# Final RMS norm of a hybrid attention and conv-MLP block on eight cores: sums of squares by token, a diagonal spread of the factors, and first taps of two steps on ScalarE

## What was changed

- The last two output tiles (6 and 7) get a bank each (`y_ps` has five banks now, the fifth being the one that `turn_ps` used), and adds and squares follow `Y_PARTS`: three pairs and two single tiles.
- The sums of squares are taken by token (`token_squares`): the squares are the stationary operand, one column of ones the moving one, so a matmul has one column and gives 128 sums, one on each partition. Two of them for each added pair and for each of the last two tiles, ten in all.
- Mean, epsilon and root are one ScalarE instruction on 128x2 (`root_tok`), with the constant `eps` as bias. VectorE takes the reciprocal of 128x2, multiplies it into two identity matrices (`token_diag`), and one matmul of ones with that spreads the factors over all partitions (`factor_ps`, in PSUM), from where VectorE's multiplies read them.
- GpSimd keeps its three adds of squares and loses its multiply. VectorE makes all four, in the order 0, 2, 3, 1, and so are the stores.
- ScalarE makes the gains of tiles 0 to 3 alone, tiles 2 and 3 behind the root; VectorE those of tiles 4 to 7, each as soon as its square is done, ahead of the reciprocal.
- ScalarE makes the first taps of step 19 too, not only of step 20. The Sqrt on one column, with its table load, stands behind the last `hid_hi`.

```diff
 CAT_ORDER = [0, 1, 2, 4, 5, 6, 7, 3]
-GAIN_ORDER = [0, 3, 1, 2]
-STORE_ORDER = [0, 1, 3, 2]
+Y_PARTS = [(0, 2), (2, 4), (4, 6), (6, 7), (7, 8)]
+Y_ORDER = [0, 2, 3, 1]
 AHEAD = 6
...
 KEY_SLOTS, KEY_RAW = 10, 4
+ACT_TAPS = FT - 2
 EARLY_ITEMS = 5
...
         ident_r, mask_r = sb("ident_r", [P, P], F32R), sb("mask_r", [P, P], F32R)
+        eps = sb("eps", [P, 1])
         ones, minus, tri = sb("ones", [P, P]), sb("minus", [P, P]), sb("tri", [P, P])
         token_diag = sb("token_diag", [P, 2 * P])
+        root_tok = sb("root_tok", [P, 2])
         rstd_tok = sb("rstd_tok", [P, TILES])
...
         score_ps, max_ps, o_ps = [bank[2], bank[0], bank[1]], [bank[4], bank[5], bank[7]], [bank[3], bank[6]]
-        map_ps, out_ps, up_ps, y_ps = bank[4:6], bank[0:3], [bank[2], bank[0], bank[1]], bank[3:7]
+        map_ps, out_ps, up_ps, y_ps = bank[4:6], bank[0:3], [bank[2], bank[0], bank[1]], bank[3:8]
+        root_ps, factor_ps = bank[0], bank[1]
...
             return 1 + (m - 1) % 3 if m else 0
+        def y_sums(k0, k1):
+            b, c0 = (k0 // 2, k0 % 2 * OWN) if k0 < KT - 1 else (KT // 2, 0)
+            return y_ps[b][:, c0:c0 + (k1 - k0) * OWN]
...
                 load_weights(i)
-            for m in STORE_ORDER:
-                if m == KT // 2 - 1:
-                    sp.wait_ge(y_normed_last, 1)
-                else:
-                    sp.wait_ge(y_normed, m + 1)
+            for n, m in enumerate(Y_ORDER):
+                sp.wait_ge(y_normed, n + 1)
                 sp.dma_start(out[:, 2 * m:2 * m + 2, :], h2[:, 2 * m:2 * m + 2, HALO:QN]).then_inc(y_stored[m], 16)
...
-            pool.wait_ge(rstdf, 1)
-            pool.wait_ge(y_gained, 2 * (GAIN_ORDER.index(KT // 2 - 1) + 1))
-            y = h2[:, KT - 2:KT, HALO:QN]
-            factors = rstd[:, 0:OWN].rearrange("p (e c) -> p e c", e=1).to_broadcast([P, 2, OWN])
-            nc.gpsimd.tensor_tensor(y, y, factors, ALU.mult).then_inc(y_normed_last, 1)
         @block.scalar
...
                         first_tap(j, w)
+                elif j == ACT_TAPS:
+                    first_tap(j, 0)
                 act.wait_ge(conv_done[0], j + 1)
                 nc.scalar.activation(cv[0][s][:, :], cv[0][s][:, :], ACT.Silu).then_inc(silu_done, 1)
-                if j == FT - 1:
-                    act.wait_ge(rstd2, 1)
-                    nc.scalar.activation(gate8[:, 0, 0:1], ones[:, 0:1], ACT.Sqrt)
+                if j == ACT_TAPS:
+                    first_tap(j, 1)
                 for i in ahead[1:]:
...
                 nc.scalar.activation(hid[s].hi[:, :], cv[1][s][:, :], ACT.Copy).then_inc(hid_hi, 1)
+            act.wait_ge(rstd2, 1)
+            nc.scalar.activation(gate8[:, 0, 0:1], ones[:, 0:1], ACT.Sqrt)
             def gains(m):
...
-            for m in range(KT // 2):
-                act.wait_ge(y_added, m + 1)
-                nc.scalar.activation(sqf[:, 2 * m:2 * m + 2, :], h2[:, 2 * m:2 * m + 2, HALO:QN], ACT.Square) \
-                    .then_inc(sqf_done, 1)
-            for m in GAIN_ORDER[:2]:
-                gains(m)
-            act.wait_ge(meanf, 1)
-            nc.scalar.activation(rstd[:, 0:OWN], rstd[:, 0:OWN], ACT.Sqrt).then_inc(rootf, 1)
-            for m in GAIN_ORDER[2:]:
-                gains(m)
+            for n, (k0, k1) in enumerate(Y_PARTS):
+                act.wait_ge(y_added, n + 1)
+                nc.scalar.activation(sqf[:, k0:k1, :], h2[:, k0:k1, HALO:QN], ACT.Square).then_inc(sqf_done, 1)
+            gains(0)
+            act.wait_ge(statf_done, 1)
+            nc.scalar.activation(root_tok[:, :], root_ps[:, 0:2], ACT.Sqrt, scale=1.0 / D, bias=eps[:, :]) \
+                .then_inc(rootf, 1)
+            gains(1)
...
                 u, to, t = 2 * j + w, cv[w][j % 2], taps(j, w)
-                if j == FT - 1:
-                    dve.wait_ge(tap_set, w + 1)
+                if j >= ACT_TAPS:
+                    dve.wait_ge(tap_set, u - 2 * ACT_TAPS + 1)
                 else:
...
                         .then_inc(tap_done, 1)
-                taps_before = 2 * u - (w if j == FT - 1 else -1)
+                taps_before = 2 * u if j < ACT_TAPS else u + 2 * ACT_TAPS - 1
                 for tap in (1, 0):
-                    if tap == 0 or j < FT - 1:
-                        dve.wait_ge(tap_done, taps_before + 1 - tap)
+                    if tap == 0 or j < ACT_TAPS:
+                        dve.wait_ge(tap_done, taps_before + 2 - tap)
                     nc.vector.scalar_tensor_tensor(to[:, :], up[w][:, tap:OWN + tap], t[tap], to[:, :], ALU.mult,
...
             hidden_lo(FT - 1)
-            for m in range(KT // 2):
-                dve.wait_ge(y_done, 2 * m + 2)
-                y = h2[:, 2 * m:2 * m + 2, HALO:QN]
-                nc.vector.tensor_tensor(y, y_ps[m][:, :].rearrange("p (e c) -> p e c", e=2), y, ALU.add) \
+            for n, (k0, k1) in enumerate(Y_PARTS):
+                dve.wait_ge(y_done, k1)
+                y = h2[:, k0:k1, HALO:QN]
+                nc.vector.tensor_tensor(y, y_sums(k0, k1).rearrange("p (e c) -> p e c", e=k1 - k0), y, ALU.add) \
                     .then_inc(y_added, 1)
-            dve.wait_ge(statf_done, 1)
-            nc.vector.tensor_scalar(rstd[:, 0:OWN], turn_ps[:, 0:OWN], 1.0 / D, EPS, ALU.mult, ALU.add).then_inc(meanf, 1)
+            for k in range(4, KT):
+                dve.wait_ge(sqf_done, 3 + max(0, k - 5))
+                y = h2[:, k, HALO:QN]
+                nc.vector.tensor_scalar(y, y, const("gf", k), None, ALU.mult).then_inc(y_gained_late, 1)
             dve.wait_ge(rootf, 1)
-            nc.vector.reciprocal(rstd[:, 0:OWN], rstd[:, 0:OWN]).then_inc(rstdf, 1)
+            nc.vector.reciprocal(root_tok[:, :], root_tok[:, :]).then_inc(rstdf, 1)
             dve.wait_ge(rstdf, 1)
-            factors_f = rstd[:, 0:OWN].rearrange("p (e c) -> p e c", e=1).to_broadcast([P, 2, OWN])
-            for m in range(KT // 2 - 1):
-                dve.wait_ge(y_gained, 2 * (GAIN_ORDER.index(m) + 1))
+            nc.vector.tensor_tensor(token_diag[:, :].rearrange("p (t c) -> p t c", t=2),
+                                    ident[:, :].rearrange("p (t c) -> p t c", t=1).to_broadcast([P, 2, P]),
+                                    root_tok[:, :].rearrange("p (t c) -> p t c", c=1).to_broadcast([P, 2, P]),
+                                    ALU.mult).then_inc(diagf_done, 1)
+            dve.wait_ge(spreadf_done, 1)
+            factors_f = factor_ps[:, 0:OWN].rearrange("p (e c) -> p e c", e=1).to_broadcast([P, 2, OWN])
+            for m in Y_ORDER:
+                if m < 2:
+                    dve.wait_ge(y_gained, 2 * m + 2)
+                else:
+                    dve.wait_ge(y_gained_late, 2 * m - 2)
                 y = h2[:, 2 * m:2 * m + 2, HALO:QN]
...
                 for m in range(KT):
-                    part = y_ps[m // 2][:, m % 2 * OWN:(m % 2 + 1) * OWN]
+                    part = y_sums(m, m + 1)
                     for y, (a, b) in enumerate(PASSES):
                         mm = nc.tensor.matmul(part, w.part(a)[:, m * P:(m + 1) * P], hid[j % 2].part(b)[:, :],
-                                              start=j == 0 and y == 0 and m % 2 == 0, stop=j == FT - 1 and y == 2,
+                                              start=j == 0 and y == 0 and (m % 2 == 0 or m == KT - 1), stop=j == FT - 1 and y == 2,
                                               skip_group_check=True)
...
+            def token_squares(m, first=False, last=False):
+                for e in range(2):
+                    mm = nc.tensor.matmul(root_ps[:, e:e + 1], sqf[:, m, e * P:(e + 1) * P], ones[:, 0:1],
+                                          start=first and e == 0, stop=last, skip_group_check=True)
+                return mm
             pe.wait_ge(rstd2, 1)
                 pe.wait_ge(sqf_added, m // 2 + 1)
-                nc.tensor.matmul(turn_ps[:, 0:OWN], ones[:, :], sqf[:, m, :], start=m == 0, stop=False)
-            pe.wait_ge(sqf_done, KT // 2)
+                token_squares(m, first=m == 0)
             for m in (KT - 2, KT - 1):
-                mm = nc.tensor.matmul(turn_ps[:, 0:OWN], ones[:, :], sqf[:, m, :], start=False, stop=m == KT - 1)
+                pe.wait_ge(sqf_done, m - 2)
+                mm = token_squares(m, last=m == KT - 1)
             mm.then_inc(statf_done, 1)
+            pe.wait_ge(diagf_done, 1)
+            nc.tensor.matmul(factor_ps[:, 0:OWN], ones[:, :], token_diag[:, :], start=True, stop=True) \
+                .then_inc(spreadf_done, 1)
```

More of the change, by code:

```diff
@@ L326, in encoder_block @@
             "dn_done", "y_done", "y_added", "sqf_done", "sqf_added", "statf_done"))
-        meanf, rootf, rstdf, y_gained, y_normed, y_normed_last = (sem(n) for n in (
-            "meanf", "rootf", "rstdf", "y_gained", "y_normed", "y_normed_last"))
+        rootf, rstdf, diagf_done, spreadf_done, y_gained, y_gained_late, y_normed = (sem(n) for n in (
```

(8 more changed lines are left out.)

## The computation

```python
def rmsnorm(x, g):
    y = x * lax.rsqrt(jnp.mean(x * x, axis=-1, keepdims=True) + EPS)
    return y * g

# one layer
z = rmsnorm(h, norm1_g) @ w_in            # q, k, v, forget logits, pooling input
a = forgetting_attention(q, k, v, f_logit)
p = multiscale_pool(u, w_pool, pool_scale)
h = h + concat([a, p]) @ w_out
up = causal_dwconv(rmsnorm(h, norm2_g) @ w_up, conv_w, conv_b)   # 3 taps and a bias
gate, val = up[..., :D_FF], up[..., D_FF:]                       # D_FF = 2688
h = h + (silu(gate) * val) @ w_down
y = rmsnorm(h, normf_g)                                          # the final norm
```

## Where the time went without the edit

| | us |
|---|---|
| two timed executions | 601.31 and 603.31, median 602.31 |
| profiled execution, whole | 601.27 |
| its span, slowest core (core 7) | 599.6 |
| spans of the eight cores | 594.4 to 599.6 |
| mean granted TensorE clock of a core, share of 2.4 GHz | 0.984 to 0.987 |
| TensorE matmuls busy | 559.7 |
| VectorE busy | 425.5 |
| ScalarE busy | 318.0 |
| GpSimd busy | 74.4 |

### Its profile

One profiled execution on the slowest core, in us unless ns is written; L12 is line 12 of the kernel. 1 busy time (PEld: TensorE's weight loads), 2 busy tenths in 40 slices (PEclk: granted clock), 3 DMA queues, 4 the chain that ended last, 5 costly groups with the idle time before them and its releaser, 6 DMA issues.

```text
span 599.6 us, 10587 instructions; the slowest of 8 cores (594.4 to 599.6 us)
## 1 busy us (share of the span) xinstructions
PE 559.7 (93%) x4032; PEld 537.2 (90%) x4032; DVE 425.5 (71%) x777; ACT 318.0 (53%) x605; POOL 74.4 (12%) x61
## 2 busy tenths in 40 slices
PE   2999997899999999998998999997999999999993
PEld 2999997799999999987786888997999999999992
DVE  4795656667374537677878774778788988898885
ACT  5664635764765321266766677673344344434444
POOL 0000000001200001385536330000000000000002
PEclk9999998899999999999999999999899999999998
DMA  8934231430343322110311132565446565655601
GB/s 232 331 124 107 71 101 52 129 128 13 88 142 99 101 69 81 44 36 2 107 36 35 37 85 98 183 197 174 147 141 201 177 183 180 198 177 177 188 1 70
DMA packets 28465, 71.07 MB, mean 119 GB/s; under 512 B 2560, under 2 KB 16000, under 8 KB 27776
## 3 DMA queue, kind: packets, MB, share of 16 engines
q1 hardware_dynamic: 28416, 70.41, 39.5%
HBM read 65.12 MB, written 1.05 MB: 110 GB/s over the span
## 4 chain that ended last, share of the span: by engine, by line
PE 80%; DVE 11%; DMA 3%; ACT 2%; issue 2%; DVEq 0%; SPq 0%; POOL 0%; ACTq 0%; POOLq 0%
PE bank L1309 41%; PE bank L1355 11%; PE bank L1593 10%; PE bank L1475 8%; PE bank L1424 2%; PE bank L1465 2%; PE bank L1466 2%; DVE xT_lo L927 2%; DMA x_raw<-in_xb 2%; DVE x_sq L945 1%; PE bank L1337 1%; DMA small<-in_small 1%; DVE rstd L955 1%; PE bank L1442 1%; DVE run_second L1003 1%
## 5 line engine op out<-in xcount | busy, mean ns | idle before, releaser
L716 ACT ACTIVATE prob<-bank,gate 128x258 f32<-128x258 f32 (+2 forms) x136 | 62.6, 471 | 50.8 <-PE bank L1466 24.2
L1475 PE MATMUL bank<-prob,V 128*65 128x258 f32 (+2 forms) x272 | 79.1, 374 | 1.4 <-ACT sums L729 1.4
L1355 PE MATMUL bank<-WV_hi,xT_hi 128*128 128x260 f32 x272 | 79.3, 292 | 0.0
L1355 PE MATMUL bank<-WV_hi,xT_lo 128*128 128x260 f32 x272 | 77.4, 285 | 0.0
L1355 PE MATMUL bank<-WV_lo,xT_hi 128*128 128x260 f32 x272 | 77.3, 284 | 0.0
L1309 PE MATMUL bank<-xk_hi,WK_hi 128*128 128x416 f32 (+1 forms) x160 | 56.4, 352 | 0.0
L1309 PE MATMUL bank<-xk_hi,WK_lo 128*128 128x416 f32 (+1 forms) x160 | 55.6, 347 | 0.0
L1309 PE MATMUL bank<-xk_lo,WK_hi 128*128 128x416 f32 (+1 forms) x160 | 55.6, 347 | 0.0
L1465 PE MATMUL bank<-Q,K 128*128 128x258 f32 (+2 forms) x136 | 52.4, 386 | 0.3 <-DVE K L988 0.3
L1355 PEld LDWEIGHTS bank<-WV_hi,xT_hi 128*128 128x128 f32 x272 | 52.0, 191 | 0.3
L1355 PEld LDWEIGHTS bank<-WV_lo,xT_hi 128*128 128x128 f32 x272 | 52.0, 191 | 0.3
(11 more groups left out here) (250 smaller groups left out, 1730.2 us busy)
## 6 DMA issues: line engine op xcount, KB each, us to landing
raw_late<-in_w_gate SPq DMA_DIRECT2D x21, 512.0 KB, 3.6
raw_late<-in_w_value SPq DMA_DIRECT2D x21, 512.0 KB, 4.4
raw_late<-in_w_down SPq DMA_DIRECT2D x21, 512.0 KB, 4.2
x_raw<-in_xb SPq DMA_DIRECT2D x14, 512.0 KB, 5.3
raw<-in_xk SPq DMA_DIRECT2D x32, 208.0 KB, 2.6
K<-K SPq DMA_DIRECT2D x8, 516.0 KB, 4.2
raw_late<-in_w_out SPq DMA_DIRECT2D x5, 512.0 KB, 5.6
raw_first<-in_w_u SPq DMA_DIRECT2D x4, 512.0 KB, 15.5
```

What stands on the lines that cost most here:

```text
L716: nc.scalar.activation(prob[s % PROBS][:, c0:QN], score_ps[s % 3][:, c0:QN], ACT.Exp, scale=SCALE, bias=gate[:, n, h:h + 1]).then_inc(exp_ ...
L1355: mm = nc.tensor.matmul(v_ps[v % 4][:, 0:VH], x.part(a)[:, k, cols], WV.part(c)[:, w0:w0 + VH], start=k == 0 and y == 0, stop=k == KT - 1 ...
L1475: nc.tensor.matmul(o_ps[h % 2][0:VD, c0:QN], V32[:, n, h, :], prob[s % PROBS][:, c0:QN], start=n == 0, stop=True, skip_group_check=True).t ...
```

## A guess before measuring

TensorE is busy 93%, but only the engine relay in the last 25 us could move: -0.28 + 0.35 - 1.02 - 0.77 = -1.7 us, from a mean of 601.96 to 600.3 us, mostly within 598.6 to 602.4.

## On the chip

The kernel needs nearly the same time, 0.38% less.

The changed kernel takes 600.02 us (median of 29 runs) against 602.52 us (28 runs) for the kernel before. The ratio is 0.9962, with a 95% interval from 0.9952 to 0.9973, so 2.3 us are gone (1.6 to 2.9), and the interval excludes "no change". Forecast were 600.3 us, and 1.7 us gained. The profiled execution took 599.85 us; its spans by core run from 593.3 to 598.0, the longest on core 0 (before 594.4 to 599.6).

The account below looks back on a forecast made before the run.

Parts of the forecast that it names:

- Term 1: Last down tile: moving the table load ends TensorE's stall, moved first taps cost nothing; -0.28 us.
- What is late next is TensorE itself: Last down tile: with the load moved, `hid_lo` ends near 583.65, ahead of TensorE's need; stall of 0.28 us goes.
- the first sign: Last down tile: it follows the one before at 0.12 us if the prediction is right.
- Term 2: From last down tile to the sums' end: VectorE's gains make GpSimd's third add wait; +0.35 us.
- Rival B: Gains and sums: no VectorE-GpSimd collision and 12 passes under 0.11 us each; -2.1 to -2.7 us, 599.6; chance 0.19.
- C: Gains beside GpSimd: all four keep GpSimd out, costing 1.45 us; sum -0.6, 601.3 us; chance 0.12.
- It is a draw: Sums behind GpSimd's last add: 12 one-column passes at 0.11 us take 1.61 us, as before.
- Rival E: Sums by token: weight loads not hidden, passes 0.36 us, costing 3.0; sum +1.3, 603.2 us; chance 0.08.
- Term 3: From the sums to the first multiply's end: 2.41 us instead of 3.43; -1.02 us.
- Term 4: From the first multiply's end to the end: four VectorE multiplies with stores, 5.1 us instead of 5.87; -0.77 us.
- The two bounds: From the first multiply's end to the end: 5.16 us by the last issue, 5.05 by the stores' data.
- Rival D: Final stores: closer 256 KB transfers wait for one another, tail stays 5.87 us; sum -0.95, 601.0 us; chance 0.11.

Follow-up runs that it names:

- x1: Kernel before with only the Sqrt table load moved behind the last `hid_hi`; ratio 0.9999 (0.9979 to 1.0018) to the kernel before.
- x2: Kernel before with only the first taps of step 19 moved to ScalarE; ratio 0.9996 (0.9980 to 1.0012) to the kernel before.
- z1: Changed kernel with the last down weights' high split ahead of ScalarE's first tap and Silu in step 19; ratio 0.9951 to the kernel before.
- z2: Changed kernel plus early weight split, fp32r squares summed directly by TensorE without GpSimd adds, six unread matmuls; ratio 0.9931 to the kernel before.
- x3: Changed kernel with sums by token undone (256-column sums, root and reciprocal on 128x256, no spread); ratio 0.9971 to the kernel before.
- x4: Kernel before with all four multiplies on VectorE, order 0, 3, 1, 2, and stores in that order; ratio 0.9983 to the kernel before.
- y1: Changed kernel with 64 equal columns instead of one in each token-sum matmul; ratio 0.9963 (0.9951 to 0.9976) to the kernel before.
- y2: Changed kernel with eight unread 256-column matmuls between and behind the token sums; no ratio, spread 0.70 us on five of six cores read.

## Looking back

### Why the prediction came out as it did

The time was right to 0.3 us, the gain short by 0.5. Terms 3 (at full clock) and 4 held, terms 1 and 2 missed, and the clock came on top.

**Term 1, the last down tile: -0.28 forecast, -0.75 measured for `hid_lo`, and as much for the tile's start on seven cores.** The step that failed is "I cost the taps at nothing, as TensorE is busy with up and down tiles until 584.1". TensorE wasn't the cover: in the kernel before it waited for `hid_lo` of step 19 on four cores and for that of step 20 on all eight. By x1 and x2 the taps were worth 0.38, and the load 0.37 instead of 0.28. The prediction read core 7, where the gap was 0.32; four other cores had 1.15. "What is late next is TensorE itself" held on one core of eight. On the others the gap is 0.78, so the first sign that the prediction named for being right (a last tile that follows at 0.12 us) failed. What is late next is the split of the last down weights, 1.07 us by z1.

**Term 2, VectorE beside GpSimd: +0.35 forecast, 0 measured.** They do collide. The four gains on VectorE, GpSimd's third add in the timeline, and the three adds together, all on core 0 (ns, least, median, most):

```profile
L1299 DVE TENSOR_SCALAR h<-h,small x4: 341/342/833, 587.1 to 588.4; 128x256 f32<-128x256 f32 x4
```

```profile
587.14 0.64 POOL L607 TENSOR_TENSOR cat<-cat 128x256 f32<-128x256 f32 x1
```

```profile
L607 POOL TENSOR_TENSOR cat<-cat x3: 637/638/641, 585.8 to 587.1; 128x256 f32<-128x256 f32 x3
```

One gain took 0.83, the others 0.34; GpSimd's third add took its usual 0.64, on all eight cores. In z2, without GpSimd, all four took 0.345 to 0.355. So the mechanism was right and the loser wrong: I let VectorE's head start decide, and it was VectorE that waited, in a place off the path. By the Trainium skill ("SBUF — State Buffer", § Who interferes with whom) whoever issues first holds the pair. The trace doesn't bear that out in the way I used it: VectorE's row starts at 587.10 and GpSimd's at 587.14, and the later one kept its pace. Rival B's first half (the term is 0) and C (kept out by four gains) are answered by these rows: the cost is 0, but not for want of a collision.

**The sums: "It is a draw" holds where the clock does.** 1.55 against the forecast 1.61, by the pitch of 0.11 that was taken from two loads. Rival E, 0.36 for a pass, fell, and so did B's passes under 0.11. The 81 ns for a load and matmul pair in the Trainium skill ("TensorE: Matmul & The Clock Gate", § Back-to-back issue gap) were not seen: twelve passes in 1.50 are 0.12 each, the last one's length included, and on core 1 their loads start 0.11 apart. What was missed is the clock: on cores 0, 4 and 7 the sums ended 0.5 to 0.8 later. The prediction had weighed a low clock for the spread alone.

**Term 3: -1.02 forecast; -0.98 at full clock, -0.70 on the mean.** The 2.41 was 2.44 on three cores, piece by piece: root 0.27 for 0.26, reciprocal 0.18 for 0.16, diagonal 0.43. On cores 0, 2, 4 and 7 it was 2.96, as the spread took 0.52 more (0.4 was named for that case), and 0.19 more on core 6. The argument "the granted clock in 590.4 to 593 was 1.00 though TensorE was idle" failed. It took a stretch behind 256-column sums for one behind one-column sums, and x3 shows that this is what differs.

**Term 4: 5.1 us from the first multiply's end forecast, 5.23 measured on the mean**, 5.01 to 5.50 by core, and 5.41 with that part alone (x4). The two bounds, by the last issue and by the data, were both near. The gain of 0.93 is larger than the 0.77 forecast, since core 7's 5.87 was below the mean of before, 6.16. Rival D, a tail that stays 5.87, fell.

The balance, from the forecast -1.7 to the -2.18 of the stretches: term 1 -0.47, term 2 -0.35, the sums at full clock -0.07, term 3 at full clock +0.04, term 4 -0.16, and the clock +0.54 (0.26 in the sums, 0.28 in the spread), which no term had. So the gain was 0.5 larger than forecast. That the time still came to within 0.3 us is luck: the forecast was subtracted from 601.96, the mean of three executions, where the median of 28 is 602.52, and the start 0.6 too low hid a gain that was forecast too small. The total gain owes something to luck too, as terms 1 and 2 erred one way and the missing clock the other.

### What to carry to other kernels

Read a stall on every core before costing what removes it: here the gap ahead of the last down tile was 0.32 us on the slowest core and 0.21 to 1.15 on the eight, and where two engines are nearly tied it looks small. Where a relay behind dense matmuls is to be shortened, see what the new, shorter matmuls do to the granted clock: an edit that saves 0.65 us at 2.4 GHz gave 0.1 here. And look for the one wait in the chain (1.29 us for a weight split that could run earlier) before rewriting the arithmetic.

### What the hardware showed that I had not expected

- The granted clock fell 1.9 to 4.8 us after the last down matmul when one-column fp32 passes followed, though a weight load went with each; with 256-column sums behind it, it fell at 5.1 to 8.4. With 64 columns it fell at 3.6 to 5.9 (y1), with added matmuls at 4.4 to 5.4 (y2).
- An fp32 matmul of 256 columns takes 0.70 for its two passes at 2.4 GHz and 1.22 at 1.2 GHz. 64 columns cost 0.05 more than one column, over the twelve passes behind the last GpSimd add.
- A VectorE `tensor_scalar` on 256 columns beside a GpSimd add went from 0.34 to 0.83, on eight cores of eight, and GpSimd's add didn't change.
